# One ring of 18 weight slots, earlier loads for the next norm stage, and stores issued by ScalarE in a two-layer mixture-of-experts encoder

## The edit

- Weights of main and over blocks go round one ring of 6 sets of 3 slots (18 slots; the three `wov` tiles are three of them). A block's set is loaded when the block six places earlier is done with it.
- No over block comes in the first six places; the 31 are spread over the others. All 18 slots are filled before the expert stage starts; the last six blocks' order is main, over, main, main, main, main.
- Router scratch (`A6`) moves to the area from `SA`, and the router's first VectorE instruction waits for the stores of `xt_scr`.
- `hA` has 8 buffers, `yA` 6, in places that are free once certain slots have been used for the last time. SyncE loads 8 residual tiles, and GpSimd the next layer's `wqkv`, `wpp` and bias, during the last expert blocks, before the phase ends; SyncE loads the first 6 `yA` tiles once the expert outputs are stored.
- `h1_scr` and `out` are stored by ScalarE's queue; SyncE only loads there.
- At the start, x is issued ahead of constants and small loads, and `wpp` and the second `wqkv` wait for the eighth tile of x; the scaling of `pws` comes after the fourth tile.
- Some semaphores are merged (those between router steps, of the two `mo` loads, of `pscale` and `gT`).

```diff
-NSLOT = 15
+NSET = 6
 NXE, NYE, LOOK = 8, 8, 6
+NHA, NYA = 8, 6
...
-    hA = [at("hA%d" % i, [128, D], F32, G_ + 4096 * i) for i in range(4)]
-    yA = [at("yA%d" % i, [128, 2, D], BF16, G_ + 16384 + 4096 * i) for i in range(3)]
-    xnb = [at("xnb%d" % i, [128, D], BF16, G_ + 28672 + 2048 * i) for i in range(2)]
+    hA = [at("hA%d" % i, [128, D], F32, G_ + 4096 * i) for i in range(NHA)]
+    yA = [at("yA%d" % i, [128, 2, D], BF16, SB + 4096 * i) for i in range(NYA)]
+    xnb = [at("xnb%d" % i, [128, D], BF16, 2048 * i) for i in range(2)]
...
-    A6 = [W_, W_ + 4096, W_ + 8192, W_ + 12288, SA, SA + 4096]
+    A6 = [SA + 4096 * i for i in range(6)]
...
     SLOT = [0, 8192, 16384, 24576] + [G_ + 8192 * i for i in range(4)] + [X_ + 8192 * i for i in range(4)]
-    SLOT += [W_ + 8192 * i for i in range(3)]
-    wslot = [at("ws%d" % i, [128, 4096], BF16, SLOT[i]) for i in range(NSLOT)]
-    wov = [at("wov%d" % i, [128, 4096], BF16, SB + 8192 * i) for i in range(3)]
+    SLOT += [SB + 8192 * i for i in range(3)] + [W_ + 8192 * i for i in range(3)]
+    wslot = [at("ws%d" % i, [128, 4096], BF16, SLOT[i]) for i in range(3 * NSET)]
...
     blocks = []
+    over = 0
     for ex_ in range(64):
         blocks.append(("main", ex_, ex_))
-        if ex_ % 2 == 1 and ex_ // 2 < NOV:
-            blocks.append(("over", ex_ // 2, 64 + ex_ // 2))
+        if ex_ >= NSET and over < NOV and (ex_ - NSET + 1) * NOV >= (over + 1) * 54:
+            blocks.append(("over", over, 64 + over))
+            over += 1
+    assert over == NOV
...
+    def block_slot(i, j):
+        return 3 * (i % NSET) + j
+    def last_of_set(k):
+        return max(range(k, NBLK, NSET))
...
+        return wslot[block_slot(i, j)][:].rearrange("p (c n) -> p c n", c=4 if j == 2 else 8)
...
+    def w_loaded(l, i):
+        return 16 * (l * len(range(i % NSET, NBLK, NSET)) + i // NSET + 1)
...
+        if l == 1:
+            e.dma_start(out=h1_d[tt * 128:(tt + 1) * 128, :], in_=hA[tt % NHA][:]).then_inc(sem("h1s%d" % (tt % NHA)), 16)
...
     def act_final(e):
-        for p in range(8):
+        for p in range(9):
             for tt in (2 * p, 2 * p + 1):
-                e.wait_ge(sem("hsum"), NT + tt + 1)
-                e.activation(out=xnb[tt % 2][:], in_=hA[tt % 4][:], func=AF.Square, accum_out=ssq[:, tt:tt + 1]).then_inc(sem("ssq"), 1)
-            act_root(e, 2, p)
+                if p < 8:
+                    e.wait_ge(sem("hsum"), NT + tt + 1)
+                    e.activation(out=xnb[tt % 2][:], in_=hA[tt % NHA][:], func=AF.Square, accum_out=ssq[:, tt:tt + 1]).then_inc(sem("ssq"), 1)
+            if p < 8:
+                act_root(e, 2, p)
+            for tt in (2 * p - 2, 2 * p - 1):
+                if p > 0:
+                    e.wait_ge(sem("fin"), tt + 1)
+                    e.dma_start(out=out_d[tt * 128:(tt + 1) * 128, :], in_=hA[tt % NHA][:]).then_inc(sem("h1s%d" % (tt % NHA)), 16)
...
+        for i in range(2):
+            e.wait_ge(sem("xt%d" % i), 16 * (l + 1) * 8)
...
     def pool_first(e, l):
+        if l == 1:
+            e.wait_ge(sem("down1"), last_of_set(5) + 1)
         pool_qkv(e, l, 0)
+        if l == 0:
+            e.wait_ge(sem("hA%d" % (NHA - 1)), 16)
+        else:
+            e.wait_ge(sem("down1"), last_of_set(0) + 1)
         e.dma_start(out=wpp[:].rearrange("p g n -> p (g n)"), in_=w_pp_d[l]).then_inc(sem("wpp"), 16)
         pool_qkv(e, l, 1)
...
     def pool_mixer(e, l):
-        for i in range(2):
-            e.memset(vS[i][:, :, :, 64:65], 1.0).then_inc(sem("v_ones"), 1)
         if l == 1:
             for tt in range(NT):
                 pool_sum(e, 0, tt)
+            e.wait_ge(sem("hsum"), NT)
+        for i in range(2):
+            e.memset(vS[i][:, :, :, 64:65], 1.0).then_inc(sem("v_ones"), 1)
...
-        for m in range(4):
-            pool_weight(e, l, m)
+        for n in range(4):
+            pool_weight(e, l, n // 3, n % 3)
         pool_copies(e, l, 36, NCOPY)
         e.wait_ge(sem("copy"), 16 * (l + 1) * NCOPY)
         e.wait_ge(sem("pb"), (l + 1) * 32)
-        for m in range(4, 12):
-            pool_weight(e, l, m)
+        for n in range(4, 15):
+            pool_weight(e, l, n // 3, n % 3)
         e.wait_ge(sem("t2"), (l + 1) * 32)
         e.wait_ge(sem("yT"), (l + 1) * 32)
         for i in range(NXE):
             e.memset(xe[i][:], 0.0).then_inc(sem("xe_clear"), 1)
+        e.wait_ge(sem("xe_clear"), NXE * (l + 1))
+        e.wait_ge(sem("wout"), 2 * NT * (l + 1))
+        for j in range(2):
+            pool_weight(e, l, 5, j)
         for i in range(3):
-            e.memset(wov[i][:], 0.0).then_inc(sem("wov_clear"), 1)
-        e.wait_ge(sem("xe_clear"), NXE * (l + 1))
-        e.wait_ge(sem("wov_clear"), 3 * (l + 1))
+            e.wait_ge(sem("hst%d" % i), 16 * (l + 1) * len(range(i, NT, 3)))
+        e.wait_ge(sem("xtk"), NT * (l + 1))
+        e.wait_ge(sem("htp"), 2 * NT * (l + 1))
+        pool_weight(e, l, 5, 2)
         for i in range(2):
             e.wait_ge(sem("xt%d" % i), 16 * (l + 1) * 8)
-        for i in range(3):
-            e.wait_ge(sem("hst%d" % i), 16 * (l + 1) * len(range(i, NT, 3)))
         e.wait_ge(sem("slots"), l + 1)
...
+    def pool_weight(e, l, i, j):
+        kind, n, _ = blocks[i]
+        landed = sem("ws%d" % block_slot(i, j))
+        if kind == "over":
+            rows = (wg_d, wu_d, wd_d)[j].rearrange("l e (p c) n -> (l e p) (c n)", p=128)
+            e.indirect_dma_start(out=wslot[block_slot(i, j)][:], out_offset=None, in_=rows,
+                                 in_offset=bass.IndirectOffsetOnAxis(ap=wix[:, n:n + 1], axis=0),
+                                 bounds_check=w_bound, oob_is_err=False).then_inc(landed, 16)
+            return
...
-    def pool_over_weights(e, l, j):
-        if j > 0:
-            e.wait_ge(sem("down1"), l * NBLK + place[64 + j - 1] + 1)
-        for n, w_d in enumerate((wg_d, wu_d, wd_d)):
-            rows = w_d.rearrange("l e (p c) n -> (l e p) (c n)", p=128)
-            e.indirect_dma_start(out=wov[n][:], out_offset=None, in_=rows,
-                                 in_offset=bass.IndirectOffsetOnAxis(ap=wix[:, j:j + 1], axis=0),
-                                 bounds_check=w_bound, oob_is_err=False).then_inc(sem("wov%d" % n), 16)
...
-        for m in range(12, NSLOT):
-            pool_weight(e, l, m)
-        pool_over_weights(e, l, 0)
         for i in range(NBLK + 2):
             if i + LOOK < NBLK:
                 pool_rows(e, l, i + LOOK)
-            if i < NBLK and blocks[i][0] == "main":
+            if i + NSET < NBLK:
                 for j in range(2):
-                    m = 3 * blocks[i][1] + j + NSLOT
-                    if m < 192:
-                        e.wait_ge(sem("gate_mm" if j == 0 else "up_mm"), l * NBLK + i + 1)
-                        pool_weight(e, l, m)
-            if 0 < i <= NBLK:
-                kind, n, _ = blocks[i - 1]
-                if kind == "main" and 3 * n + 2 + NSLOT < 192:
-                    e.wait_ge(sem("down1"), l * NBLK + i)
-                    pool_weight(e, l, 3 * n + 2 + NSLOT)
-                if kind == "over" and n + 1 < NOV:
-                    pool_over_weights(e, l, n + 1)
+                    e.wait_ge(sem("gate_mm" if j == 0 else "up_mm"), l * NBLK + i + 1)
+                    pool_weight(e, l, i + NSET, j)
+            if 0 < i and i - 1 + NSET < NBLK:
+                e.wait_ge(sem("down1"), l * NBLK + i)
+                pool_weight(e, l, i - 1 + NSET, 2)
             if i >= 2:
                 pool_store(e, l, i - 2)
+            if l == 0 and i == last_of_set(0) + 1:
+                pool_first(e, 1)
...
-    def sp_load(e, n, tt):
-        if tt >= 4:
+    def sp_h(e, n, tt):
+        src = x_d if n == 0 else hp_d
+        if tt >= NHA:
             if n < 2:
-                e.wait_ge(sem("xnb"), n * NT + tt - 3)
+                e.wait_ge(sem("xnb"), n * NT + tt - NHA + 1)
             if n > 0:
-                e.wait_ge(sem("h1s%d" % (tt % 4)), 16 * ((n - 1) * 4 + tt // 4))
-        src = x_d if n == 0 else hp_d
-        e.dma_start(out=hA[tt % 4][:], in_=src[tt * 128:(tt + 1) * 128, :]).then_inc(sem("hA%d" % (tt % 4)), 16)
-        if n > 0:
-            if tt >= 3:
-                e.wait_ge(sem("hsum"), (n - 1) * NT + tt - 2)
-            e.dma_start(out=yA[tt % 3][:], in_=y2_d[tt * 256:(tt + 1) * 256, :].rearrange("(p k) n -> p k n", k=2)).then_inc(sem("yA%d" % (tt % 3)), 16)
-    def sp_norm(e, l):
+                e.wait_ge(sem("h1s%d" % (tt % NHA)), 16 * ((n - 1) * NT // NHA + tt // NHA))
+        e.dma_start(out=hA[tt % NHA][:], in_=src[tt * 128:(tt + 1) * 128, :]).then_inc(sem("hA%d" % (tt % NHA)), 16)
+    def sp_y(e, n, tt):
+        if tt >= NYA:
+            e.wait_ge(sem("hsum"), n * NT + tt - NYA + 1)
+        e.dma_start(out=yA[tt % NYA][:], in_=y2_d[tt * 256:(tt + 1) * 256, :].rearrange("(p k) n -> p k n", k=2)).then_inc(sem("yA%d" % (tt % NYA)), 16)
+    def sp_ahead(e, l):
```

(98 more changed lines are left out.)

34 lines of the change are left out of this document (12 added, 22 removed).

## What the kernel has to compute

```python
def reference(x, ...):
    h = x
    for l in range(2):
        h = h + hybrid_mixer(rmsnorm(h, norm_mix_g[l]), ...)   # dilated attention + pooling, gates, projection
        h = h + hierarchical_moe(rmsnorm(h, norm_ffn_g[l]), ...)
    return rmsnorm(h, norm_final_g)

def hierarchical_moe(xn, ...):        # 64 experts, top-1 group, then top-2 experts in it, blocks of 128 rows
    def expert_block(args):
        xb, e = args
        h = jax.nn.silu(xb @ w_gate_e[e]) * (xb @ w_up_e[e])    # 1024 -> 512
        return h @ w_down_e[e]                                  # 512 -> 1024
```

## The kernel as it stood

| what | before |
|---|---|
| time, median of 3 runs | 4211.6 us (4210.89 to 4238.26) |
| the profiled execution's own time / its span | 4215.97 us / 4214.6 us (core 0; the cores 4161.9 to 4214.6 us) |
| busy share PE / DVE / ACT / POOL | 60% / 26% / 21% / 23% |
| queue of GpSimd (q0) | 565.92 MB, 72.2% of 16 engines |
| queue of SyncE (q1) | 113.66 MB, 8.5% |
| chain that ended last: `DMA wov<-w_gate_e,wix` | 27% of the span |
| the same: `DMA yA<-y_scr` / `DMA out<-hA` | 3% / 1% |

### One profiled run, no edit

The page is one execution under the profiler, slowest core; times in us unless marked ns, Lnnn a source line. Parts: engine busy times, 40 slices in busy tenths (PEclk is TensorE's granted clock), DMA queues, the critical chain, the costliest instruction groups (busy, mean ns, idle before and its releaser), DMA issues.

```text
span 4214.6 us, 60206 instructions; the slowest of 8 cores (4161.9 to 4214.6 us)
## 1 busy us (share of the span) xinstructions
PE 2515.1 (60%) x22544; PEld 1762.0 (42%) x22544; DVE 1079.0 (26%) x2081; ACT 892.5 (21%) x1637; POOL 966.7 (23%) x1129
## 2 busy tenths in 40 slices
PE   3885859654556556567158575985555655655630
PEld 1442424443444444445035342444444444444520
DVE  2242535441111111111233252555111111111122
ACT  2332312101111111112132241210111211221221
POOL 0000000213333333333210000020333333333322
PEclk9897879767888888889578787996788888888875
DMA  6657798639999999995665778981999999999924
GB/s 138 111 102 121 134 150 168 162 59 200 192 199 193 201 193 200 194 200 131 190 156 101 119 126 125 167 175 77 171 189 204 188 206 190 201 196 198 213 84 162
DMA packets 169735, 683.41 MB, mean 162 GB/s; under 512 B 62000, under 2 KB 78512, under 8 KB 115184
## 3 DMA queue, kind: packets, MB, share of 16 engines
q0 software_dynamic: 120112, 565.92, 72.2%
q1 hardware_dynamic: 49344, 113.66, 8.5%
HBM read 1470.59 MB, written 196.87 MB: 396 GB/s over the span
## 4 chain that ended last, share of the span: by engine, by line
DMA 51%; PE 35%; issue 6%; DVE 3%; ACT 3%; POOL 1%; POOLq 1%; SPq 0%; DVEq 0%; ACTq 0%
DMA wov<-w_gate_e,wix 27%; PE ps_S L654 9%; PE ps_B L654 5%; DMA wb_scr<-w_gate_e 5%; PE ps_S L629 5%; DMA wb_scr<-w_up_e 5%; DMA wb_scr<-w_down_e 4%; PE ps_S L505 4%; DMA yA<-y_scr 3%; PE ps_B L532 3%; DMA mo_scr<-obf 2%; PE ps_B L358 2%; ACT xeT L827 2%; PE ps_B L555 1%; DMA out<-hA 1%
## 5 line engine op out<-in xcount | busy, mean ns | idle before, releaser
L654 PE MATMUL ps_S<-xeT,wov 128*128 128x128 bf16 x3968 | 346.8, 272 | 595.2 <-DMA wov<-w_gate_e,wix 590.7
L654 PEld LDWEIGHTS ps_S<-xeT,wov 128*128 128x128 bf16 x3968 | 338.8, 133 | 602.8 <-issue 602.8
L1230 DVE TENSOR_TENSOR hw<-sil,ps_S 128x512 bf16<-128x512 f32 x128 | 88.0, 687 | 1439.0 <-PE ps_S L654 1044.9
L654 PE MATMUL ps_S<-xeT,ws 128*128 128x128 bf16 x4224 | 273.6, 222 | 163.6 <-ACT xeT L827 103.5
L654 PEld LDWEIGHTS ps_S<-xeT,ws 128*128 128x128 bf16 x4224 | 249.3, 114 | 182.3 <-issue 181.7
L831 ACT ACTIVATE sil<-ps_S 128x512 f32<-128x512 f32 x128 | 76.6, 598 | 1062.1 <-PE ps_S L654 800.4
L654 PE MATMUL ps_B<-xeT,ws 128*128 128x128 bf16 x3968 | 231.7, 219 | 94.6 <-ACT xeT L827 94.6
L1346 POOL DMA_INDIRECT xe<-xt_scr,xix x190 | 201.5, 1060 | 296.5 <-DVE xix L1199 239.3
L654 PEld LDWEIGHTS ps_B<-xeT,ws 128*128 128x128 bf16 x3968 | 223.7, 113 | 101.2 <-issue 101.2
L358 PE MATMUL ps_B<-xnT,wqkv 128*128 128x512 bf16 x768 | 211.3, 427 | 88.3 <-DVE xnT L907 50.4
L1336 POOL DMA_DIRECT2D ws<-w_down_e x96 | 53.7, 559 | 884.6 <-PE ps_S L629 860.0
(11 more groups left out here) (197 smaller groups left out, 3688.8 us busy)
## 6 DMA issues: line engine op xcount, KB each, us to landing
ws<-w_gate_e POOLq DMA_DIRECT2D x96, 1024.0 KB
ws<-w_up_e POOLq DMA_DIRECT2D x96, 1024.0 KB
ws<-w_down_e POOLq DMA_DIRECT2D x96, 1024.0 KB
ws<-wb_scr POOLq DMA_DIRECT2D x96, 1024.0 KB
wb_scr<-w_gate_e POOLq DMA_DIRECT2D x32, 1024.0 KB, 11.2
wb_scr<-w_up_e POOLq DMA_DIRECT2D x32, 1024.0 KB, 11.5
wb_scr<-w_down_e POOLq DMA_DIRECT2D x32, 1024.0 KB, 10.4
hp_scr<-hE SPq DMA_DIRECT2D x32, 512.0 KB, 9.1
```

Of the source, the lines that this page charges most:

```text
L654: t = e.matmul(out=bank(n)[:, fc * 128:(fc + 1) * 128], lhsT=w[:, c, fc, :], rhs=xeT[k][:, c, :], start=(c == 0), stop=(c == 7))
L1230: e.tensor_tensor(out=hw[k][:], in0=sil[k][:], in1=bank(up_bank(i) + 1), op=ALU.mult).then_inc(sem("hw"), 1)
```

## Timing with the edit

New time over old: 0.9543, so faster.

| what | before | after |
|---|---|---|
| time, median of 4 runs | 4211.25 us (4208.08 to 4238.26) | 4050.74 us (4016.51 to 8345.04) |
| ratio, 95% interval | | 0.9543 (0.9488 to 0.9598): faster |
| forecast | | 3985 us, 3925 to 4075 |

What follows compares the result with a forecast made beforehand. The prediction took the DMA engines to bound the expert stages, and waits for tile loads the norms. Its terms, 110 + 55 + 70 + 12 - 20 = 227 us saved, gave 3985 us, between 3925 and 4075 us.

Steps and rivals of the forecast that it cites:

- The DMA engines bound the expert stage, so a deeper ring of weights buys nothing in its middle: Middle of the expert stages, 1600 to 1900 us: DMA share 1.01 at 199 GB/s, so a deeper ring alone gains nothing.
- The strongest opposite case: Expert stages: over blocks starve main loads, DMA share falls to about 0.85, 300 us lost, 4285 us; chance of slower 0.02.
- Six more slots ahead of the stage give 32 us a layer, less 10 us because the first refill waits for block 0: Ahead of each expert stage: six more 1.05 MB slots filled while DMA idles, about 32 us less, minus some 10 us.
- Block order in the queue takes 33 us a layer off the end: End of each expert stage: last weights arrive with only the last block left to do, about 33 us less a layer.
- the 110 forecast for the experts: Both ends of the expert stages together: about 55 us a layer, 110 us in all.
- Between the layers 55 us, in the final norm 70 us: Between layers: eight and six tiles ahead give about 4.5 us a tile, 55 us less; final norm about 70 us less.
- The start 12 us: Start of the kernel: the change may give 12 us.
- More weight traffic beside the router's stores costs 10 us a layer: Router: more weight traffic beside its small stores, and a wait for them, cost 10 us a layer.

## Review

### Why the time fell by 192 us and not by 227

The main cause of the gain is that loads were moved out of stretches where the DMA engines are the bound, or where a ring of three or four buffers gates the next tile, into stretches and buffers with room. About half came from depth alone: with 8 residual and 6 output buffers and all else as before, the kernel was faster by 104 us by the ratio 0.9757 (0.9688 to 0.9826), 83 us by its stages. In the whole change, on the same chip, the expert stages are 100 us shorter in all (1103.8 and 1094.1 us to 1057.1 and 1040.9 us), the final norm 50 us, the time between the layers 45 us. The start gave 22 us, and mixer and router took back 35 us. That is 182 us by the stages, where this chip's ratio of 0.9536 makes 198 us and its fastest executions before and after differ by 193 us; the rest is not assigned to a stage. The 192 us of the heading are the first chip's, by its ratio 0.9543 (0.9488 to 0.9598).

**The DMA engines bound the expert stage, so a deeper ring of weights buys nothing in its middle: right.** Their share was 1.01 at 199 GB/s in the middle of the stage before (197 GB/s over a longer window) and is 1.01 at 195 GB/s with 18 slots. The strongest opposite case, that over blocks holding a set would starve the queue down to a share of 0.85, did not come about. Nor are the 590.7 us which the profile of before puts down to the over blocks' weights a cost of that size: with those loads left out the kernel was faster by 1.4% (0.9861, 0.9818 to 0.9903), and TensorE waited 536.8 us for gathers in the same queue.

**Six more slots ahead of the stage give 32 us a layer, less 10 us because the first refill waits for block 0: right in kind, the discount was wrong.** With the last six slots filled after the router instead, the expert stages took 31.7 and 31.1 us more.

**Block order in the queue takes 33 us a layer off the end: mis-sized.** With all of the change but those six slots late, the expert stages were 15 and 22 us shorter than without it. The end did come as forecast: the last 44 us of compute with the DMA at 0.04 became 12 us with the DMA at 0.48. But the step counted the bytes of the stage as fixed, and 4.2 MB of residual tiles for the next norm were now issued beside the last weights. With these tiles issued after the last up product the expert stages took 1031.8 and 1021.0 us, and the stage between the layers took 10 us more. What the tiles cost is only bounded: 11 to 12 us a stage against a kernel on the same chip that issues them early but also fills 14 slots later, 25 and 20 us against the whole change on another chip. Together with the step before, 100 us of the 110 forecast for the experts came.

**Between the layers 55 us, in the final norm 70 us: 45 and 50 us.** The reason held: each load waited for a buffer and a store, and with the deeper rings alone GpSimd's wait for the expert outputs in the final norm fell from 115.3 to 46.3 us. The pace of 4.5 us a tile between the layers was reached: the whole change adds a tile every 4.2 us instead of 8.6 us, and the 15 steps from the first add to the last take 65 us less (63.8 us, where on the same chip the kernel without over weights' loads, its rings as before, has 129.2 us). What the step left out is what stands around them. The first add came 28.4 instead of 21.6 us after the last down product, and the norm, projections and stores behind the last add took 37.9 instead of 24.3 us, 20 us back. In the final norm the adds went from 9.0 to 5.3 us a tile. They went at 4.6 us with the rings alone, where the stage was 8 us shorter: with the early loads the first add comes sooner (11.5 instead of 17.0 us), but the adds take 80.0 instead of 69.5 us and the end behind them 17.6 instead of 14.1 us. Whether ScalarE's stores cause this was not tried.

**The start 12 us: 22 us.** From 123 us to 101 us until the first weight copy. The 12 us had no working behind them, and which of the edits at the start gave the 22 us was not tried. By luck they cover 10 us of what the other steps missed.

**More weight traffic beside the router's stores costs 10 us a layer: right in kind, mis-sized.** Mixer and router together took 22 us and 13 us more on the same chip, with three stores of `xt_scr` on the chain (25.24, 20.42 and 15.80 us) where the kernel before had one of 25.04 us. With 14 of the slots filled only after the last of these stores had landed, the stores took a median of 3.8 us instead of 15.8 us (13.1 us in another kernel on the same chip with the weights where the change has them), and mixer and router 30 us and 33 us less than in that kernel; the kernel ran in 3951.19 us where the kernel before, on the same chip, took 4204.44 us at best, 6.0% below it. So the idle DMA engines ahead of the expert stage (0.07 from 880 to 915 us before) were the right place, but the change did not put the loads there: its added traffic runs from 740 to 838 us, beside the mixer's last stores, and 838 to 880 us stay idle at a share of 0.00. The Trainium skill, page "DMA: Bandwidth & Descriptors", section "Issuing engines are not separate DMA queues", says that transfers begun by ScalarE, SyncE or GpSimd all end on the same 16 DMA engines and interleave there; these traces agree: a store from SyncE's queue lands in a median of 15.8 us beside weight loads from GpSimd's, and in 3.8 us without them.

### What to carry to other kernels

Where one queue keeps the DMA engines full, read a wait as a place in the queue and not as a cost: here the stage became shorter by the bytes moved ahead of it (31 us a layer) and by an end without a long tail of compute, while taking away the transfers that a wait of 590.7 us named made the whole kernel only 1.4% faster. When loads are moved ahead of such a stage, look at the windows for where the engines idle and start the loads there, by waiting for the last small transfer that the chain needs; here that wait alone was worth 30 us a layer, about as much as the six extra slots. A ring of three or four tiles whose loads wait for stores is a cheap thing to deepen first: here it gave about half of the gain.

### What the runs showed of the hardware

One of nine executions of the changed kernel took 8345.04 us, twice the usual time, while all cores' records show a granted clock of 1.000 throughout. One of its matmul lines (in ns: minimum, median, maximum), on a core of 8344.0 us span and on one of 5195.9 us, and the same line in the usual execution:

```profile
L509 PE MATMUL ps_S<-xnT,wgt x1024: 854/1161/1161, 886.6 to 5819.4; 128*128 128x512 bf16 x171
```

```profile
L509 PE MATMUL ps_S<-xnT,wgt x1024: 607/722/723, 640.0 to 3597.9; 128*128 128x512 bf16 x171
```

```profile
L509 PE MATMUL ps_S<-xnT,wgt x996: 376/379/634, 442.6 to 2726.0; 128*128 128x512 bf16 x200
```

The same 128x512 matmul takes a median of 1161, 722 or 379 ns, and the recorded clock says nothing of it. VectorE is not slower: its product for `hw` takes a median of 687 ns on the slowest core and 689 ns in the usual execution. The Trainium skill, page "TensorE: Matmul & The Clock Gate", section "Seeing it yourself", warns that the clock events of a trace can be unreliable; this execution agrees, and its cause is open. Here the duration of a known matmul told it where the clock column did not.

The loads of empty over blocks move next to nothing, yet they show on the page: with the 186 of them gone the page's line for HBM reads fell from 1470.59 to 1080.52 MB, which is 186 times 2.1 MB, while the bytes landed by the queue stayed (565.92 and 565.81 MB) and the DMA's pace in the middle hardly changed (195 GB/s with rings alone on the same chip, 197 GB/s without the loads). That line seems to count what was asked for, not what was moved.
